# A backbone layer on eight cores: own units and gates in a new order, with slots, steps and sums placed anew

## The chip, the cores and the metric

The kernel runs on all 8 cores of one Trainium2 chip, as one program per core. There is no exchange between the cores: each computes the layer for its own 64 of the 512 latent tokens, and what all tokens need (the gates of the recurrence over 512 latent and 256 context tokens) every core computes for itself. The metric is the time on the device of the slowest core, in microseconds (us). Cores 0 to 3 and 4 to 7 are the two dies.

## The reference, cut to what matters

```python
sh1, sc1, g1, sh2, sc2, g2 = adaln(c, w_ada, b_ada)             # silu(c) @ w_ada: 2048 x 12288
h_lat = modulate(rms_norm(x, norm1_gain), sh1, sc1)             # 512 tokens; the context likewise, 256
lat = jnp.split(h_lat @ w_in, cuts, axis=-1)                    # u, v | q, i, f_fwd, f_bwd, g
a = gelu(u) * (einsum('hts,bnshd->bnthd', w_s, rms_norm(gelu(v))) + b_s)      # 8 heads, chunks of 128
f = lb + (1 - lb) * sigmoid(z);  k = 1 - f                      # gates, both directions, 8 heads
out = hgrn2_chunk_scan(q, k, v, log(f))                         # decayed scores of q and k, times v
y = rms_norm(out_fwd + flip(out_bwd), o_gain) * silu(g)
x = x + g1 * (concat([a, y]) @ w_out)
h = modulate(rms_norm(x, norm2_gain), sh2, sc2)
x = x + g2 * (square(relu(h @ w_ff1)) @ w_ff2)
return rms_norm(x, final_gain)
```

Heads 0 to 3 of the recurrence scan the tokens in raster order, heads 4 to 7 in column order. All numbers are float32, and the weights, some 320 MB for each core, are read from memory once.

## The kernel before

**Units.** The weights of the projections come as units of 512 KB (128 partitions x 1024 numbers). Units 0 to 11 are pairs of gates for the first heads. Units 12 to 95 are the middle stage: 64 own units (eight groups of eight, `OWN_GROUPS`: q, v, v, q, g, g, u, u for the core's own 64 or 128 tokens) and 20 gate units (`gate_units`, two halves for each direction of a head; heads 0 and 1, and the forward direction of heads 2 and 3, are done with the pairs). Units 96 to 111 are the values (`take_values`, 16 units). From there on 288 ring units hold the output projection and the two layers of the MLP.

**Arithmetic.** TensorE takes a gate unit as rounded parts: ScalarE rounds the raw unit into a high half (`hi`, L562), GpSimd subtracts to get the low half (`lo`, L531), and three matmuls (L1395 to L1397) use them. Own units are used raw (L1293, L1373). ScalarE then makes the gate out of its PSUM bank by a sigmoid and a scaling (L647, L651). VectorE prepares a head's decayed keys (`prep_raster`, `prep_column`, from L926 and L946 on), and TensorE makes the head's scores in seven steps (`scores`, L1317 and L1319) and one far part (`far_scores`, L1348); between two steps VectorE merges the last result (L1071, L1074). When a head's far part is done, ScalarE rounds the scores (`keep_scores`, L662, L665) and VectorE keeps the rest (`keep_rest`, L1083, L1086).

**Second adaLN.** The other 128 tiles of the modulation's weights (512 KB each, three slots) are multiplied and summed by VectorE, one instruction a tile (`ada`, L898).

**What sets the order.** `BETWEEN` gives the number of own units ahead of each gate unit. `STEP_AT` gives for each head the unit, and the eighth of it, ahead of which TensorE does each scores step. `PLAN` gives how many adaLN tiles VectorE sums ahead of a head's preparation, behind it, behind each step and at the end; what is left is summed behind `keep_rest(7)`, in the values stage. ScalarE's tasks are hung on gate units by `after`; its queue also issues the loads of units from 24 on (`load_next`, L587), each as soon as the unit that had the slot before is used. The raw slots are one ring of six for gates and own units together (`slot_of`). SyncE's queue issues the adaLN loads (L495) and all others (L485), in order; but for five ring units placed among the last adaLN tiles (`RING_BEHIND`), the ring's loads stand behind the 128th adaLN tile, and several ring slots lie in memory that the adaLN tiles use, so they wait until all 128 are summed:

```python
elif what[0] == "ada":
    sp.wait_ge(ada_summed, 2 * ADA_COLUMNS)
```

## Time and profile before

| what | value |
|---|---|
| median of 3 runs | 1096.09 us (1094.23 to 1097.52) |
| profiled execution | 1098.57 us, of it the span of the slowest core 1096.8 us |
| spans of the cores 0 to 7 | 1085.9, 1083.2, 1094.8, 1091.1, 1078.5, 1092.5, 1085.1, 1096.8 us |
| mean granted TensorE clock | 0.958 to 0.970 of full speed |
| busy on core 7 | PE 899.7 us (82%), DVE 445.8 (41%), ACT 205.0 (19%), POOL 101.3 (9%) |
| moved on core 7 | 321.81 MB, mean 293 GB/s |

PE is TensorE's matmuls, PEld its weight loads, DVE is VectorE, ACT ScalarE, POOL GpSimd and SP SyncE; ACTq and SPq are the DMA queues of ScalarE and SyncE. L898 is line 898 of the kernel. A row of a timeline has the start, the time until the last of its instructions ended, and in brackets how long the engine sat idle before it and what it waited for. The first line of the page names the slowest core, here core 7; rows of another core say so. Core 7 begins the middle stage at 174.07 us, the values at 523.57, and the ring's last unit lands at 1086.04.

### The profile page before, as it was taken

The page shows a single profiled execution, that of the slowest core. Times are in us where ns is not written, and L with a number is a line of the kernel's source. Part 1 is how long each engine was busy: PE and PEld are TensorE (multiplying, and loading weights), DVE is VectorE, ACT ScalarE, POOL GpSimd, SP SyncE. Part 2 cuts the span into 40 slices and gives each one's busy share as a digit, 9 for nine tenths or more (in the row PEclk, how much of TensorE's full clock was granted, in tenths as well). Part 3 has the DMA queues.
Part 4 walks back from the last instruction along what each step waited for, and adds up shares of the span by engine and source line. Part 5 has one row for each costly group of instructions (what it writes and reads, how often), then busy time and mean ns, then how long its engine had stood idle before and what let it go on. Part 6 is the DMA issues. An engine that isn't in the chain of part 4 may idle for free.

```text
span 1096.8 us, 12597 instructions; the slowest of 8 cores (1078.5 to 1096.8 us)
## 1 busy us (share of the span) xinstructions
PE 899.7 (82%) x5060; PEld 525.7 (48%) x5060; DVE 445.8 (41%) x900; ACT 205.0 (19%) x340; POOL 101.3 (9%) x68
## 2 busy tenths in 40 slices
PE   0399999779688989999999999887777776767676
PEld 0167765556466767778899872422212121212121
DVE  4635653867777777877774421300000000000001
ACT  5422332211311303130534210100000000000000
POOL 0213330211202212131000000000000000000000
PEclk9989998899898999999999998899999999999998
DMA  9999999888576786878488999999999999999996
GB/s 286 335 309 312 340 328 302 265 283 252 173 269 230 231 268 220 261 257 278 135 277 289 303 315 332 330 336 329 333 338 326 339 326 336 334 324 338 334 326 234
DMA packets 89098, 321.81 MB, mean 293 GB/s; under 512 B 11728, under 2 KB 11856, under 8 KB 88272
## 3 DMA queue, kind: packets, MB, share of 16 engines
q1 hardware_dynamic: 76368, 274.87, 76.3%
q10 hardware_dynamic: 12672, 46.14, 12.6%
q8 instruction: 40, 0.66, 0.2%
q14 instruction: 18, 0.15, 0.1%
HBM read 320.45 MB, written 0.52 MB: 293 GB/s over the span
## 4 chain that ended last, share of the span: by engine, by line
DMA 38%; PE 28%; DVE 8%; issue 2%; SPq 1%; ACT 0%; DVEq 0%
DMA ring<-in_w_stream 34%; PE bank L1293 5%; DMA ada_w<-in_w_adat 4%; PE bank L1395 3%; DVE ada_w L898 3%; PE bank L1396 2%; PE bank L1397 2%; PE bank L1440 2%; PE bank L1426 2%; PE bank L1441 2%; PE bank L1442 2%; PE bank L1317 2%; PE bank L1456 2%; SPq L485 1%; PE bank L1494 1%
## 5 line engine op out<-in xcount | busy, mean ns | idle before, releaser
L898 DVE SCALAR_TENSOR_TENSOR ada_w<-ada_w,c_row 128x1024 f32<-128x1024 f32 x128 | 166.8, 1315 | 85.4 <-DMA ada_w<-in_w_adat 85.1
L1293 PE MATMUL bank<-ring,hid 128*64 128x512 f32 x512 | 136.5, 622 | 52.7 <-DMA ring<-in_w_stream 52.5
L1293 PE MATMUL bank<-ring,xs 128*64 128x512 f32 x512 | 133.5, 624 | 37.7 <-DMA ring<-in_w_stream 34.3
L531 POOL TENSOR_TENSOR lo<-raw,hi 128x512 fp32r<-128x512 f32 x64 | 101.1, 1599 | 401.1 <-ACT hi L562 401.1
L1395 PE MATMUL bank<-hl,hi 128*128 128x512 f32 x320 | 118.4, 370 | 5.3 <-POOL lo L531 5.3
L1396 PE MATMUL bank<-hl,hi 128*128 128x512 f32 x320 | 112.0, 350 | 0.0
L1397 PE MATMUL bank<-hl,lo 128*128 128x512 f32 x320 | 111.8, 349 | 0.0
L1293 PEld LDWEIGHTS bank<-ring,hid 128*64 128x64 f32 x512 | 26.5, 136 | 156.9 <-DMA ring<-in_w_stream 154.2
L1293 PEld LDWEIGHTS bank<-ring,xs 128*64 128x64 f32 x512 | 29.1, 138 | 129.1 <-DMA ring<-in_w_stream 110.4
L1177 DVE TENSOR_TENSOR hid<-squares 128x256 f32<-128x256 f32 x16 | 6.8, 426 | 191.4 <-ACT squares L712 191.4
L1167 DVE SCALAR_TENSOR_TENSOR x<-bank,mod,x 128x64 f32<-128x64 f32 x16 | 3.4, 278 | 190.3 <-PE bank L1494 190.3
L1395 PEld LDWEIGHTS bank<-hl,hi 128*128 128x128 f32 x320 | 63.2, 197 | 23.1 <-issue 7.0
L705 ACT ACTIVATE turn_in<-bank 128x512 f32<-128x512 f32 x24 | 14.3, 597 | 294.3 <-PE bank L1293 294.3
L1396 PEld LDWEIGHTS bank<-hl,hi 128*128 128x128 f32 x320 | 63.4, 198 | 8.0 <-issue 0.5
L1397 PEld LDWEIGHTS bank<-hl,lo 128*128 128x128 f32 x320 | 63.3, 198 | 7.7
L1230 PE MATMUL bank<-ada_w,cs_wide 128*32 128x256 f32 x512 | 35.4, 415 | 36.9 <-DMA ada_w<-in_w_ada 36.8
L562 ACT ACTIVATE hi<-raw 128x1024 fp32r<-128x1024 f32 x32 | 33.9, 1059 | 165.1 <-DMA raw<-in_w_gates 134.8
L1265 PE MATMUL bank<-hl,hi 128*128 128x512 f32 (+1 forms) x128 | 50.6, 395 | 8.9 <-DVE hl L876 8.9
L1440 PE MATMUL bank<-s_hi,hl 128*128 128x256 f32 x192 | 57.2, 298 | 0.0
L1441 PE MATMUL bank<-s_lo,hl 128*128 128x256 f32 x192 | 54.2, 282 | 0.0
L1442 PE MATMUL bank<-s_hi,hl 128*128 128x256 f32 x192 | 54.2, 282 | 0.0
L1266 PE MATMUL bank<-hl,hi 128*128 128x512 f32 (+1 forms) x128 | 47.9, 374 | 0.0
(180 smaller groups left out, 1154.6 us busy)
## 6 DMA issues: line engine op xcount, KB each, us to landing
ring<-in_w_stream SPq DMA_DIRECT2D x288, 512.0 KB, 18.9
ada_w<-in_w_adat SPq DMA_DIRECT2D x128, 512.0 KB, 6.3
raw<-in_w_stream ACTq DMA_DIRECT2D x68, 512.0 KB, 6.9
ada_w<-in_w_ada SPq DMA_DIRECT2D x64, 512.0 KB, 10.2
raw<-in_w_gates ACTq DMA_DIRECT2D x20, 512.0 KB, 7.0
x_all<-in_xt SPq DMA_DIRECT2D x4, 1536.0 KB, 16.7
raw<-in_w_gates SPq DMA_DIRECT2D x12, 512.0 KB, 13.6
early<-in_w_stream SPq DMA_DIRECT2D x6, 512.0 KB, 12.7
```

Of the source, the lines that this page charges most:

```text
L531: pool.tensor_tensor(lo_of(u)[:, half], raw_of(u)[:, half], hi_of(u)[:, half].bitcast(F32), ALU.subtract).then_inc(lo_done, 1)
L898: dve.scalar_tensor_tensor(w, w, 1.0, c_row[:, half], ALU.mult, ALU.mult, accum_out=sums[:, n:n + 1]).then_inc(ada_summed, 1)
L1230: mm = pe.matmul(B_ADA1[32 * a:32 * a + 32, 0:wide], cs_wide[:, k], ada1_w[n % ADA1_SLOTS][:, at:at + wide], start=(k < 2), stop=(k >= KT ...
L1265: pe.matmul(dst, wh, h_hi[:, kt, t], start=start, stop=False, skip_group_check=True)
L1266: pe.matmul(dst, wh, h_lo[:, kt, t], start=False, stop=False, skip_group_check=True)
L1293: mm = pe.matmul(dst[half * OWN:(half + 1) * OWN, :], src[:, 2 * i + half, 0:OWN], raw_of(u)[:, half * HALF:(half + 1) * HALF], start=firs ...
L1395: pe.matmul(dst, wh, h_hi[:, kt, t], start=(kt == 0), stop=False)
L1396: pe.matmul(dst, wh, h_lo[:, kt, t], start=False, stop=False)
L1397: mm = pe.matmul(dst, wl, h_hi[:, kt, t], start=False, stop=(kt == KT - 1))
L1440: pe.matmul(dst, hh, s_hi[:, g, b], start=(b == 0), stop=False)
L1441: pe.matmul(dst, hh, s_lo[:, g, b], start=False, stop=False)
L1442: mm = pe.matmul(dst, hlow, s_hi[:, g, b], start=False, stop=(b == 5))
```

## The change

The own units are spread evenly between the gate units: group 0 stands ahead of the first two gates, and from there two to four own units ahead of each gate, one at least between most. Gate units take the raw slots 0 and 1 and own units the slots 2 to 5, and ScalarE issues its loads in the order in which their slots come free (`SCALAR_LOADS`). Heads 1 and 3 have their gates in a buffer of their own (`gates_1`, before only head 1), so ScalarE waits less for the preparation before. The places of all steps, of the adaLN sums and of ScalarE's tasks are set anew, and the mixing of the gMLP values moves from the second half of head 4 to the start of head 5.

```diff
 
-BETWEEN = (5, 5, 6, 2, 2, 2, 2, 3, 3, 2, 3, 3, 2, 2, 2, 2, 2, 2, 2, 2, 2)
+BETWEEN = (8, 0, 4, 4, 4, 4, 4, 4, 3, 3, 2, 3, 3, 2, 3, 3, 2, 3, 3, 2)
 
 
 def stream_order():
 
     own = iter([("own", n, i) for n in range(len(OWN_GROUPS)) for i in range(8)])
     gates = iter([("gate", h, d, half) for h in range(2, HEADS) for d in ((0, 1) if h >= RASTER_HEADS else (1,)) for half in range(2)])
-    order = [("pair", i) for i in range(PAIR_UNITS)] + [next(own) for _ in range(8)]
+    order = [("pair", i) for i in range(PAIR_UNITS)]
     for between in BETWEEN:
         order += [next(own) for _ in range(between)]
         order += [gate for gate in (next(gates, None),) if gate]
...
+STEP_AT = {
+    0: [(21, 0), (21, 4), (21, 6), (22, 0), (24, 0), (26, 0), (26, 3), (26, 5)],
+    1: [(30, 0), (31, 4), (31, 6), (32, 0), (34, 0), (36, 1), (36, 3), (36, 5)],
+    2: [(40, 0), (41, 4), (41, 6), (42, 0), (44, 0), (46, 1), (46, 3), (46, 5)],
+    3: [(50, 0), (51, 4), (51, 6), (52, 0), (54, 0), (55, 1), (55, 4), (55, 6)],
+    4: [(61, 0), (62, 7), (65, 0), (66, 2), (66, 5), (67, 0), (70, 1), (70, 3)],
+    5: [(73, 3), (77, 0), (77, 3), (77, 6), (79, 0), (81, 2), (81, 5), (81, 7)],
+    6: [(87, 0), (88, 6), (90, 0), (92, 2), (92, 5), (93, 0), (95, 1), (95, 3)],
+    7: [(97, 0), (98, 0), (98, 1), (99, 0), (99, 1), (100, 0), (100, 1), (101, 0)],
+}
-    (10, 0, 0, (0, 1, 1, 1, 1, 1, 1), 2), (0, 0, 1, (1, 1, 1, 1, 0, 1, 1), 2), (0, 0, 2, (1, 1, 2, 1, 2, 1, 1), 1), (1, 0, 2, (1, 1, 1, 2, 1, 2, 1), 0),
-    (0, 1, 4, (1, 1, 1, 1, 1, 1, 1), 0), (0, 1, 4, (1, 1, 1, 1, 1, 1, 1), 0), (0, 1, 4, (1, 1, 1, 1, 1, 1, 1), 1), (1, 1, 3, (2, 2, 2, 2, 2, 2, 2), 3))
+    (7, 0, 0, (1,) * 7, 1), (0, 0, 1, (1,) * 7, 1), (0, 0, 1, (1,) * 7, 1), (0, 0, 1, (1,) * 7, 1),
+    (2, 1, 3, (1,) * 7, 0), (1, 1, 3, (1,) * 7, 0), (1, 1, 3, (1,) * 7, 0), (1, 1, 3, (2,) * 7, 0))
...
-def ring1_place(u):
-
-    return u if u < PAIR_UNITS else u - EARLY
+OWN_PLACE = {u: i for i, u in enumerate(u for u in OWN_OF if u >= PAIR_UNITS + EARLY)}
 
 
 def slot_of(u):
 
-    return (u - U_VALUES) % 3 + VALUES_SLOT if u >= U_VALUES else ring1_place(u) % RAW1
+    if u >= U_VALUES:
+        return (u - U_VALUES) % 3
+    if u < PAIR_UNITS:
+        return u % RAW1
+    return 2 + OWN_PLACE[u] % 4 if u in OWN_OF else SPLIT_INDEX[u] % 2
...
-
-def ring1_unit(place):
-    return place if place < PAIR_UNITS else place + EARLY
-
-
 
 U_SCALAR = PAIR_UNITS + EARLY + RAW1
+
+SCALAR_LOADS = sorted(range(U_SCALAR, U_OUT), key=user_before)
 
...
-        gates_1 = work("gates_1", 59, [P, 2 * SEQ + CTX])
+        gates_1 = work("gates_1", 65, [P, 2 * SEQ + CTX])
...
-            for u in range(PAIR_UNITS, U_SCALAR):
+
...
 
-            next_load = U_SCALAR
+            next_load = 0
 
             def load_next():
 
                 nonlocal next_load
             def loads_before(end):
 
-                while next_load < U_OUT and user_before(next_load) < end:
...
                 act.wait_ge(unit_used, (PAIR_UNITS - 1 if first_phase else gate_at(h, d, 1)) + 1)
                 if h == 1:
-                    act.wait_ge(unit_used, PAIR_UNITS + EARLY)
+                    act.wait_ge(unit_used, PAIR_UNITS + 3)
                 elif h:
-                    act.wait_ge(prep_done, 1 if h == 2 else h)
+
+                    act.wait_ge(prep_done, h - 1 if h <= RASTER_HEADS else h)
                 elif d == 0:
                     act.wait_ge(lb_ready, 1)
                 fwd, bwd, bwd_ctx = PAIR_BANKS[h] if first_phase else (B_F, B_B, B_CB[:, 0:CTX])
-                if h == 1:
+                if h in (1, 3):
                     pairs = [(gates_1[:, SEQ:2 * SEQ], bwd[:]), (gates_1[:, 2 * SEQ:], bwd_ctx)] if d else [(gates_1[:, 0:SEQ], fwd[:])]
...
-            for n in range(3, 7):
-                own_tasks(n, next_gate(n))
+            def before_hi(end, *task):
+
+                after(SPLIT[SPLIT_INDEX[end] + HI1] - 1, *task)
+
+            def among(u, *task):
+
+                last = max(v for v in SPLIT if v < u)
+                after(SPLIT[SPLIT_INDEX[last] + HI1], *task)
+
+            for h in range(2):
+                for d in range(2):
+                    after(gate_at(2, 1, 0), gate, h, d)
+            own_tasks(0, gate_at(2, 1, 1))
+            for h in (2, 3):
+                before_hi(gate_at(h, 1, 1), gate, h, 0)
+                before_hi(gate_at(h, 1, 1), gate, h, 1)
+            before_hi(gate_at(4, 0, 1), gate, 4, 0)
+            before_hi(gate_at(4, 1, 1), gate, 4, 1)
+            for h in range(3):
+                if h == 2:
+                    among(STEP_AT[h][STEPS][0], gmlp_root)
+                among(STEP_AT[h][STEPS][0], keep_scores, h)
+            for n in range(1, 4):
+                own_tasks(n, SPLIT[SPLIT_INDEX[max(v for v in SPLIT if v < own_end(n))] + HI1])
+            among(STEP_AT[3][STEPS][0], keep_scores, 3)
+            own_tasks(4, gate_at(5, 1, 1))
+            after(gate_at(5, 1, 1), gate, 5, 0)
+            before_hi(gate_at(5, 1, 1), gate, 5, 1)
+            among(STEP_AT[4][STEPS][0], keep_scores, 4)
+            own_tasks(5, gate_at(6, 1, 0))
+            after(gate_at(6, 1, 1), gate, 6, 0)
+            among(STEP_AT[5][STEPS][0], keep_scores, 5)
+            before_hi(gate_at(6, 1, 1), gate, 6, 1)
+            own_tasks(6, gate_at(7, 0, 1))
+            before_hi(gate_at(7, 0, 1), gate, 7, 0)
+            after(gate_at(7, 1, 1), keep_scores, 6)
 
             for u in range(PAIR_UNITS, U_VALUES):
                 if u in SPLIT_INDEX:
-                    loads_before(max(SPLIT[SPLIT_INDEX[u] - HI1], user_before(u) + 1))
+                    loads_before(SPLIT[SPLIT_INDEX[u] - HI1] + 1)
                     hi(u)
                 for task, args in tasks.get(u, ()):
                     task(*args)
-                if u == gate_at(HEADS - 1, 1, 1) + 1:
-                    gate(HEADS - 1, 1)
-                    keep_scores(HEADS - 2)
-
+            gate(HEADS - 1, 1)
             loads_before(U_VALUES)
             keep_turned(0)
...
 
-                if h == 0:
-                    settled()
-                    dve.wait_ge(prep_done, 2)
             for n in TURNED[:-1]:
-                steps.setdefault((next_gate(n), 4) if n else (own_end(0) + 2, 0), []).append((turn_own, (n,)))
 
-            steps.setdefault((gate_at(4, 1, 1), 0), []).insert(0, (mix_values, ()))
```

`BETWEEN` sums to 64 in both, so the units are the same. `PLAN` of before places 110 adaLN tiles ahead of `keep_rest(7)` and that of after 98; 18 and 30 are left behind it. Head 7's own tiles among its steps go from 22 to 19.

TensorE, the first own units of the middle stage and the first gate (early and raw are units in their slots, hl the activations, hi and lo the halves of the gate's weights, own_sb the own group that is turned). Before:

```order
L1293 MATMUL bank<-early_85,chunk 64x512 x2
L1293 MATMUL bank<-raw_59,chunk 64x512 x4
L1373 MATMUL bank<-raw_59,chunk 128x512 x2
L1300 MATMUL bank<-const,own_sb 128x64 x4
L1373 MATMUL bank<-raw_59,chunk 128x512 x8
L1395 MATMUL bank<-hl,hi_60 128x512
L1396 MATMUL bank<-hl,hi_60 128x512
L1397 MATMUL bank<-hl,lo_157 128x512
```

and after:

```order
L1300 MATMUL bank<-early_85,chunk 64x512 x2
L1300 MATMUL bank<-raw_59,chunk 64x512 x4
L1402 MATMUL bank<-hl,hi_60 128x512
L1403 MATMUL bank<-hl,hi_60 128x512
L1404 MATMUL bank<-hl,lo_157 128x512
...
L1402 MATMUL bank<-hl,hi_60 128x256
L1403 MATMUL bank<-hl,hi_60 128x256
L1404 MATMUL bank<-hl,lo_157 128x256
L1307 MATMUL bank<-const,own_sb 128x64 x4
L1402 MATMUL bank<-hl,hi_60 128x512
```

Five units of group 1 (L1373) stood between group 0 and the first gate; now the gate follows at once, and the turn of group 0 (L1307, L1300 before) stands within it.

VectorE, the end of the last head's steps and the sums of adaLN tiles (ada_w) around `keep_rest(7)` (s_lo out of s_hi). Before, where the row of an adaLN sum comes 18 times behind the pair of s_lo:

```order
L1074 COPY_PREDICATED score<-mask,bank 128x256
L898 SCALAR_TENSOR_TENSOR ada_w,ada_sums<-ada_w,c_row 128x1024
L898 SCALAR_TENSOR_TENSOR ada_w,mod_52<-ada_w,c_row 128x1024
L898 SCALAR_TENSOR_TENSOR ada_w,ada_sums<-ada_w,c_row 128x1024
L898 SCALAR_TENSOR_TENSOR ada_w,mod_52<-ada_w,c_row 128x1024
L898 SCALAR_TENSOR_TENSOR ada_w,ada_sums<-ada_w,c_row 128x1024
L1083 TENSOR_TENSOR s_lo<-bank,s_hi 128x2x64
L1086 TENSOR_TENSOR s_lo<-score,s_hi 128x4x64
L898 SCALAR_TENSOR_TENSOR ada_w,mod_52<-ada_w,c_row 128x1024
L898 SCALAR_TENSOR_TENSOR ada_w,ada_sums<-ada_w,c_row 128x1024
```

and after, where it comes 30 times behind it:

```order
L1084 COPY_PREDICATED score<-mask,bank 128x256
L908 SCALAR_TENSOR_TENSOR ada_w,mod_52<-ada_w,c_row 128x1024
L908 SCALAR_TENSOR_TENSOR ada_w,ada_sums<-ada_w,c_row 128x1024
L1084 COPY_PREDICATED score<-mask,bank 128x256
L908 SCALAR_TENSOR_TENSOR ada_w,mod_52<-ada_w,c_row 128x1024
L908 SCALAR_TENSOR_TENSOR ada_w,ada_sums<-ada_w,c_row 128x1024
L1090 TENSOR_TENSOR s_lo<-bank,s_hi 128x2x64
L1093 TENSOR_TENSOR s_lo<-score,s_hi 128x4x64
L908 SCALAR_TENSOR_TENSOR ada_w,mod_52<-ada_w,c_row 128x1024
L908 SCALAR_TENSOR_TENSOR ada_w,ada_sums<-ada_w,c_row 128x1024
L908 SCALAR_TENSOR_TENSOR ada_w,mod_52<-ada_w,c_row 128x1024
```

Three sums have moved from ahead of the pair to behind it, and nine more come from earlier heads.

ScalarE, between two gates (raw is a unit's slot, from w_gates for a gate and from w_stream for an own unit; hi the rounded gate; s_hi the rounded scores). Before:

```order
L587 DMA raw_59<-in_w_gates 128x1024 [waits unit_used]
L562 ACTIVATE hi_60<-raw_59 128x1024 [waits unit_used,raw_landed1]
L587 DMA raw_59<-in_w_stream 128x1024 [waits unit_used] x5
L587 DMA raw_59<-in_w_gates 128x1024 [waits unit_used]
L562 ACTIVATE hi_60<-raw_59 128x1024 [waits unit_used,raw_landed1]
L587 DMA raw_59<-in_w_stream 128x1024 [waits unit_used] x2
```

and after:

```order
L585 DMA raw_59<-in_w_gates 128x1024 [waits unit_used]
L560 ACTIVATE hi_60<-raw_59 128x1024 [waits unit_used,raw_landed1]
L585 DMA raw_59<-in_w_stream 128x1024 [waits unit_used] x4
L661 ACTIVATE s_hi<-bank 128x6x64 [waits far_done]
L585 DMA raw_59<-in_w_gates 128x1024 [waits unit_used]
L560 ACTIVATE hi_60<-raw_59 128x1024 [waits unit_used,raw_landed0]
L585 DMA raw_59<-in_w_stream 128x1024 [waits unit_used] x3
```

A gate's load and the own units' loads alternate as before, but the loads behind a rounding now come in groups of three or four where it was five and two, and the rounding of scores stands right behind such a group.

## Rows read from the trace of the kernel before

**Rows 1.** the page's first line: the slowest core's span, in brackets all cores'

```profile
span 1096.8 us, 12597 instructions; the slowest of 8 cores (1078.5 to 1096.8 us)
```

**Rows 2.** windows by stage: length, busy PE PEld DVE ACT POOL, PEclk, DMA, GB/s

```profile
174.07:357.30 183.23, 154.15 (x685) 103.41 (x686) 125.94 (x275) 38.13 (x53) 30.49 (x18) 0.89 0.78 249
357.30:523.20 165.90, 160.00 (x934) 124.67 (x934) 127.05 (x269) 38.21 (x56) 35.30 (x22) 0.99 0.77 252
523.60:638.20 114.60, 112.44 (x990) 103.94 (x991) 68.67 (x142) 41.54 (x87) 0.00 (x0) 0.99 0.79 255
638.20:1086.10 447.90, 343.45 (x1506) 104.30 (x1504) 24.59 (x70) 25.87 (x54) 0.00 (x0) 0.98 0.99 333
```

**Rows 3.** the chain that ended last, core 7: start, length, what

```profile
1070.02 16.02 DMA ring<-in_w_stream
```

**Rows 4.** timeline of VectorE, core 7: start, length, engine, line, operation

```profile
636.97 1.23 DVE L898 SCALAR_TENSOR_TENSOR ada_w<-ada_w,c_row 128x1024 f32<-128x1024 f32 x1 [2.17 <-DMA ada_w<-in_w_adat]
```

**Rows 5.** the same chain on core 4

```profile
1049.41 18.70 DMA ring<-in_w_stream
```

**Rows 6.** timeline of VectorE, core 4

```profile
616.81 1.22 DVE L898 SCALAR_TENSOR_TENSOR ada_w<-ada_w,c_row 128x1024 f32<-128x1024 f32 x1 [0.20 <-DMA ada_w<-in_w_adat]
```

**Rows 7.** TensorE's waits, 174 to 523 us: total, times, longest us

```profile
PE bank L1319 <- DVE score L1074: 12.3, 4, 6.9
PE bank L1395 <- POOL lo L531: 5.3, 1, 5.3
PE bank L1317 <- DVE score L1074: 4.8, 3, 3.7
```

**Rows 8.** timeline of VectorE: the seventh adaLN tile of the stage

```profile
189.85 1.22 DVE L898 SCALAR_TENSOR_TENSOR ada_w<-ada_w,c_row 128x1024 f32<-128x1024 f32 x1 [3.53 <-DMA ada_w<-in_w_adat]
```

**Rows 9.** timeline of VectorE: first and last piece of two preparations

```profile
234.50 0.42 DVE L946 TENSOR_TENSOR keys<-gates,const 128x256 f32<-128x256 f32 x1
240.53 0.22 DVE L964 TENSOR_TENSOR met<-kq 128x64 f32<-128x64 f32 x1
522.11 0.69 DVE L926 TENSOR_TENSOR gates<-gates,const 128x512 f32<-128x512 f32 x1
532.34 0.69 DVE L1001 TENSOR_TENSOR keys<-keys 128x512 f32<-128x512 f32 x1
```

**Rows 10.** timeline of TensorE: a turn, a gate half, two own units

```profile
184.17 1.00 PE L1300 MATMUL bank<-const,own_sb 128*128 128x64 f32 x8
433.05 0.50 PE L1395 MATMUL bank<-hl,hi 128*128 128x512 f32 x1
441.63 1.94 PE L1293 MATMUL bank<-raw,chunk 128*64 128x512 f32 x8
443.50 1.10 PE L1317 MATMUL bank<-q_t,keys 128*128 128x64 f32 x8
```

**Rows 11.** timeline of VectorE: the start of the values stage's run

```profile
595.41 0.29 DVE L1083 TENSOR_TENSOR s_lo<-bank,s_hi 128x128 fp32r<-128x128 f32 x1 [4.84 <-ACT s_hi L665]
595.95 1.22 DVE L898 SCALAR_TENSOR_TENSOR ada_w<-ada_w,c_row 128x1024 f32<-128x1024 f32 x1
```

**Rows 12.** timeline of TensorE: the first values instruction

```profile
523.57 0.87 PE L1426 MATMUL bank<-const,hl 128*128 128x128 f32 x6 [0.43 <-ACT gates L651]
```

**Rows 13.** adaLN loads (L495), 590 to 632 us, sixteen of them

```profile
DMA to landing us min/median/max: 4.9/5.9/7.7
```

**Rows 14.** timeline of ScalarE: the last value unit's load

```profile
635.05 0.33 ACTq L587 DMA_DIRECT2D raw<-in_w_stream  x1
```

**Rows 15.** adaLN loads (L495), 536.5 to 540 us, three of them

```profile
DMA to landing us min/median/max: 3.4/4.7/4.8
```

**Rows 16.** timeline of ScalarE: the first gate's rounding, and loads behind it

```profile
194.94 1.06 ACT L562 ACTIVATE hi<-raw 128x1024 fp32r<-128x1024 f32 x1 [5.92 <-DMA raw<-in_w_gates]
194.94 2.78 ACTq L587 DMA_DIRECT2D raw<-in_w_stream  x5
```

**Rows 17.** the page's DMA issues: issues, KB each, median us to landing

```profile
raw<-in_w_stream ACTq DMA_DIRECT2D x68, 512.0 KB, 6.9
```

47 lines of the change are left out of this document (10 added, 37 removed).

## The prediction

> **What bounds the kernel now.** I read the spans of the eight cores first: 1078.5 to 1096.8 us [rows 1]; the slowest is core 7, which the page profiles. Next came the busy time by stage, to see which resource each stage is short of. From 174 to 523 us (the middle stage, units 12 to 95) nothing is full: TensorE is busy for 154.15 of 183.23 us and for 160.00 of 165.90, VectorE for some three quarters, the DMA engines for 0.78 and 0.77 [rows 2]. From 638 us the DMA share is 0.99 at 333 GB/s: the ring stage is bound by its loads.
>
> Then the chain of waits: its last long piece is the landing of the last ring unit, at 1070.02 + 16.02 = 1086.04 us [rows 3]. What sets that landing? SyncE's queue is in order, and all 128 adaLN tiles stand ahead of nearly all ring units in it. VectorE sums the last tile at 636.97, done at 638.12 [rows 4]; from there to the last landing 447.9 us pass. On core 4 the last sum starts at 616.81 and ends at 617.96, and the last landing is at 1049.41 + 18.70 = 1068.11 [rows 5, 6]: 450.2 us. So the end stands a fixed 450 us behind the last adaLN sum, 10.7 more follow to the span's end, and what the change is worth is how far it moves that sum. It consists of the middle stage's length and of what is left to sum in the values stage.
>
> **The middle stage.** TensorE's idle time there is 183.23 - 154.15 + 165.90 - 160.00 = 35.0 us [rows 2]; the largest waits are for scores from VectorE, 12.3 us in four, and 5.3 us for the first gate's low half [rows 7]. The granted clock is 0.89 in the first part and 0.99 in the second; 154.15 x 0.89 + 160.00 x 0.99 = 295.6 us is the work at full clock, so slowness costs 314.15 - 295.6 = 18.5 us. The stage thus has 53.5 us over its work, and the work itself is not changed: the same 20 gates, 64 own units and scores of heads 0 to 6, in another order. Nine adaLN sums of 1.22 us leave VectorE's part here (88 for heads 0 to 6 before, 79 after), which makes its preparations no later; nothing is counted for that.
>
> What stays idle after the change, place by place:
> - The first step of head 0 needs its preparation, which now stands behind seven adaLN tiles, not ten. The seventh is summed at 189.85 + 1.22 = 191.07 now [rows 8]. A preparation took from 234.50 to 240.53 + 0.22 = 6.25 us [rows 9]. So it is ready near 197.3, or 198.8 if SyncE's new order of the first twelve units holds that tile up by one landing, some 1.5. TensorE comes there at 174.07 + 8 own units of 0.94 (441.63 to 443.50 is two of them) + one gate of 8.58 (433.05 to 441.63) [rows 10] + a turn of 1.00 (the row at 184.17) = 191.2. I take 6.5 us (6 to 7.6).
> - Group 0's results are read within the gate behind it: 0.75. Head 3's last step behind the mixing: 1.
> - Steps 4.0 and 5.0: the preparation of a column head took from 522.11 to 532.34 + 0.69 = 10.9 us [rows 9], and only about 10.4 us of TensorE's work stand between far 4 and step 5.0. 1.5 (0 to 3) and 2 (0.5 to 4).
> - Own loads that ScalarE issues behind a gate's rounding: 1.5 (0.6 to 5).
>
> Together 13.3 us (6 to 22). The slow clock goes with the idle time: 18.5 us where 29 idled, 0.99 where 6 did. I take 10 (3 to 18). So 53.5 - 23.3 = 30 us are saved; the ends give 13.5 and 44.5. What covers the gates' rounding and their low halves is a gate's own 8.58 us; if that cover goes, the price is rival 2 below.
>
> **The values stage.** It pays for this. Before, 18 adaLN tiles are summed behind keep_rest(7); now 30, the nine and three that stood just ahead of it. That run starts when VectorE has the last head's rounded scores from ScalarE, after a wait of 4.84 us at 595.41; the first tile is at 595.95 [rows 11], 72.4 us behind the stage's start at 523.57 [rows 12]. The steps that start two slots earlier don't move it, as ScalarE's task stays at the same place among the values' units. The 18 took 638.12 - 595.95 = 42.2 us: three, already landed, at 1.22, and 15 at 2.57. VectorE waits for landings there, in three slots, because the tiles take 4.9 to 7.7 us from issue to landing [rows 13] beside the value units that ScalarE loads, the last of them at 635.05 [rows 14], 111.5 us into the stage. Three tiles with little beside them took 3.4 to 4.8 [rows 15]: (4.3 + 1.22) / 3 = 1.84 us a tile.
>
> The new run: three tiles to 76.1 us into the stage, 13.8 tiles at 2.57 while value units are loaded, 13.2 at 1.84 = 24.3, so it ends 135.8 us into the stage, where before it was 638.12 - 523.57 = 114.6: 21.2 later. The ends are 12 x 1.59 = 19 (the ring's own rate: 524,288 bytes at 333 GB/s [rows 2]) and 12 x 2.57 = 31. The stage also starts 1.9 us later behind the middle stage, because the last gate is no longer followed by two own units that hide ScalarE's two passes over it (its wait is 0.43 now [rows 12]). 23 in all, 21 to 33. TensorE's own work there (112.44 of 114.60 us [rows 2]) and what follows it have time until the first ring units land, and cost nothing while the adaLN run is later.
>
> The Trainium skill bears on this price. "DMA: Bandwidth & Descriptors", section "Where 436 GB/s comes from", says that for transfers from HBM the HBM side binds, at about 358 GB/s a core; by that, as an estimate, a tile is 1.46 us, the twelve are 17.6, and the sum would be 3.5 us better. The trace has 255 GB/s in this stage, so here the three slots bind and not the memory, and I keep the measured spacing. The same page, under "Issuing engines are not separate DMA queues", says that loads started by different engines share the same DMA engines and interleave; the trace agrees (4.9 to 7.7 against 3.4 to 4.8 us), and that speaks against the change, since the tiles are moved to where ScalarE loads too.
>
> **The sum.** -30 + 23 = -7 us on the profiled execution, 1098.57 (span 1096.8 and 1.77 around it): 1091.6. That execution lies 2.5 above the median of the runs shown, 1096.09, so on the median it is 1089.
>
> **Rivals.**
> 1. The run stays at 2.57 us a tile to its end: -30 + 31 + 1.9 = +3; or the clock stays slow in all of the first part, 18.5 where 10 was taken: -7 + 8.5 = +1.5. Either is no change that can be told: near 1098. For it: 2.57 has held over 15 tiles. Against it: 13 of the tiles come when no value unit is loaded any more.
> 2. Slower: own units late at each group. Their loads are issued by ScalarE behind a gate's rounding, which waits for that gate's landing (5.92 us at the first gate now; five loads leave at the moment it starts [rows 16]). Three or four loads now leave together while TensorE is in one gate, and must land within its 8.58 us; the median is 6.9 [rows 17]. At the ring's rate the fourth lands 3 x 1.59 = 4.8 us after the first, while TensorE uses them up in 3 x 0.94 = 2.8: 2 us late a group, in ten groups 20 us. It decides once the first of a group takes over 8.6 us. Then the stage gains 10, pays 23, and the time is 1096 + 13 = 1109. A stage that is held by VectorE's preparations at every head, so that the new order does not do what it says, would come out there too.
> 3. The whole gain arrives: the twelve tiles cost nothing, because the 450 us hang on TensorE's start of the values and not on the sums. Then -30 + 1.9 = -28 reach the end: 1068. For it: the largest waits of the middle stage are TensorE's [rows 7], and the chain's long pieces are the ring's landings, not the sums. Against it: cores 7 and 4 keep 448 and 450 us from their own last sums, and the ring waits for the sums by program. "Perfetto Trace Analysis", section "Optimization Strategies" (the Trainium skill), is on this rival's side: it says to keep the matmul engine as highly used as can be, and to mend what makes it wait; no row before shows that TensorE's waits end at the last landing.
>
> **How the numbers follow.** The forecast 0.48, rival 1 0.22, rival 2 0.20, rival 3 0.10. The forecast's own range is 1089 with -9 and +8: 1080 to 1097. For 8 in 10 I reach to half of rival 2 and to part of rival 3: 1076 to 1106. A measurement of this kernel tells 0.3%, 3.3 us, from no change. Faster by more: 0.38 of the forecast, 0.04 of rival 1, 0.10 of rival 3 = 0.52. Within it: 0.09 + 0.11 + 0.02 = 0.22. Slower: 0.01 + 0.07 + 0.18 = 0.26.
>
> **What would show it.** Right: the middle stage is 319 us long where it was 349, with some 13 us idle, 6 of them before head 0's first step, and a clock near 0.94 in its first part; the run behind keep_rest(7) takes 63 us, at 2.6 a tile and below 2 after the last value load; the last ring landing is still 447 to 451 us behind the last sum. Wrong: own units waited for between gates (rival 2), a run of over 70 us (rival 1), or a ring stage that no longer keeps its 450 us from the last sum (rival 3). It would also fail if another core than 7 ends last for a reason of its own, since all was read from cores 7 and 4.

## The result, and the profile after

The changed kernel is slower by 1.1%: its time is 1.0114 times that of the kernel before, with a 95% interval of 1.0059 to 1.0169, some 12 us. Its executions ran 1103.93, 1106.93, 1108.83 and 1115.02 us beside 1094.23 to 1097.52. Executions in which one die ran at a lower clock (two more of the changed kernel, at 1151 and 1153 us) are left out of every ratio, while of the profiles in the table those of deep6kt10, back12 and short9 have some cores at a lower clock. The forecast was 1089, the range 1076 to 1106.

The page's first line of the profiled execution, as [rows 1]:

```profile
span 1105.1 us, 12593 instructions; the slowest of 8 cores (1085.5 to 1105.1 us)
```

The slowest core is now core 2. To compare like with like I read core 7 first, from which the prediction was worked. Its busy time by stage, with the columns of [rows 2] (two parts of the middle stage, the values to the last adaLN sum, the ring):

```profile
174.80:340.00 165.20, 150.71 (x740) 104.99 (x739) 112.58 (x260) 40.44 (x57) 25.22 (x18) 0.94 0.76 261
340.00:499.30 159.30, 151.83 (x878) 116.74 (x878) 124.22 (x268) 34.06 (x49) 31.38 (x20) 0.99 0.78 259
501.60:639.00 137.40, 129.25 (x1122) 116.11 (x1122) 78.47 (x157) 43.45 (x91) 0.00 (x0) 0.98 0.76 245
639.00:1085.60 446.60, 336.18 (x1374) 92.19 (x1374) 24.50 (x72) 23.57 (x48) 0.00 (x0) 0.97 1.00 333
```

TensorE's waits there, with the columns of [rows 7], four of seven rows (two of the others are for steps, 2.1 and 2.0 us):

```profile
PE bank L1326 <- POOL lo L529: 10.8, 1, 10.8
PE bank L1307 <- ACT own_sb L599: 3.4, 1, 3.4
PE bank L1300 <- DMA raw<-in_w_stream: 1.8, 2, 1.5
PE bank L1326 <- DVE score L1084: 1.4, 1, 1.4
```

The middle stage ends at 499.3 us and not at 523.1. TensorE idles in it for 165.20 - 150.71 + 159.30 - 151.83 = 22.0 us, where it was 35.0. The values stage gives all of that back: the last adaLN sum is again near 639 us, and the ring keeps its distance. VectorE's rows on core 7, as [rows 4] and [rows 11], and the last ring landing in the chain, as [rows 3]:

```profile
573.36 0.29 DVE L1090 TENSOR_TENSOR s_lo<-bank,s_hi 128x128 fp32r<-128x128 f32 x1 [18.00 <-ACT s_hi L664]
573.90 1.22 DVE L908 SCALAR_TENSOR_TENSOR ada_w<-ada_w,c_row 128x1024 f32<-128x1024 f32 x1
637.78 1.22 DVE L908 SCALAR_TENSOR_TENSOR ada_w<-ada_w,c_row 128x1024 f32<-128x1024 f32 x1 [1.46 <-DMA ada_w<-in_w_adat]
```

```profile
1069.01 16.05 DMA ring<-in_w_stream
```

The run of 30 sums takes 638.94 - 573.90 = 65.0 us, and ahead of it VectorE stands idle for 18.0 us, where it was 4.84. Core 7 alone ends 1.5 us earlier than before (1095.3 to 1096.8), but cores 1, 2, 3 and 4 end 7.6 to 11.8 us later.

So the rest goes by means over the eight cores of a profile, since any one core scatters. The middle stage runs from TensorE's first own unit to the end of unit 95; "to the run" is from the values' start to keep_rest(7); "last sum" is the end of the last adaLN sum behind the middle stage's end; "ring" is from there to the start of TensorE's last matmuls on the last ring unit. Two numbers are two profiles; a ratio is that of a kernel's runs to those of the kernel before, with its interval; one time is a single run.

| kernel | tiles, heads 0 to 6 / run | middle stage | to the run | the run | last sum | ring | time |
|---|---|---|---|---|---|---|---|
| before | 88 / 18 | 341.0, 340.2 | 72.4, 71.4 | 40.9, 40.6 | 113.7, 112.4 | 450.3, 450.1 | 1 |
| changed | 79 / 30 | 321.8 | 71.8 | 66.4 | 140.5 | 447.9 | 1.0114 (1.0059 to 1.0169) |
| before30 | 79 / 30 | 325.6 | 72.2 | 67.6 | 140.2 | 447.5 | 1105.4 us |
| back12 | 88 / 18 | 349.2, 348.5 | 72.0, 72.2 | 40.2, 40.5 | 114.5, 115.0 | 450.2, 449.8 | 1.0111 (1.0087 to 1.0135) |
| dummy9 | 79 / 30 | 327.4 | 71.8 | 66.5 | 140.7 | 447.5 | 1106.3 us |
| short9 | 88 / 18 | 351.0, 348.4 | 74.0, 71.2 | 41.1, 40.3 | 117.4, 113.8 | 449.3, 450.7 | 1121, 1102 us |
| prep0 | 79 / 30 | 320.0 | 71.7 | 66.6 | 140.6 | 448.0 | 1098.9 us |
| fill6 | 79 / 24 | 328.5 | 71.4 | 57.0 | 130.7 | 448.6 | 1.0013 (0.9993 to 1.0033) |
| kt10 | 79 / 30 | 326.1 | 59.6 | 69.1 | 131.0 | 447.7 | 1094.7 us |
| deep6 | 79 / 30 | 327.2 | 71.4 | 55.8 | 129.4 | 452.9 | 1099.5 us |
| deep6kt10 | 79 / 30 | 329.2 | 58.9 | 56.2 | 117.4 | 455.5 | 0.9931 (0.9895 to 0.9968) |
| oldorder | 79 / 30 | 327.2 | 58.8 | 56.5 | 115.8 | 454.8 | 0.9940 (0.9912 to 0.9968) |
| best | 79 / 27 | 319.9 | 58.3 | 52.5 | 113.1 | 455.8 | 0.9872 (0.9844 to 0.9901) |
| best39 | 70 / 36 | 315.4 | 58.7 | 69.2 | 130.2 | 452.9 | 0.9938 (0.9917 to 0.9959) |

Changed, fill6, kt10 and deep6 have one and the same middle stage: 321.8 to 328.5, 325.9 on their mean.

### The profile page after: what moved, and what is told of

Read it like the earlier page. It is cut to its first block, busy times and chain, and to the rows that moved or that the text cites. A ratio compares the mean times of both kernels' runs of the same rounds, so it can differ in the third digit from the quotient of the medians.

```text
span 1105.1 us, 12593 instructions; the slowest of 8 cores (1085.5 to 1105.1 us)
## 1 busy us (share of the span) xinstructions
PE 895.3 (81%) x5060; PEld 517.6 (47%) x5060; DVE 440.0 (40%) x900; ACT 205.5 (19%) x340; POOL 98.9 (9%) x68
## 4 chain that ended last, share of the span: by engine, by line
DMA 49%; PE 36%; DVE 8%; SPq 3%; issue 2%; ACT 1%; POOL 0%; DVEq 0%; ACTq 0%
DMA ring<-in_w_stream 34%; DMA ada_w<-in_w_ada 7%; DMA ada_w<-in_w_adat 6%; PE bank L1300 6%; PE bank L1402 4%; PE bank L1403 4%; PE bank L1404 4%; SPq L482 3%; DVE ada_w L908 2%; PE bank L1433 2%; PE bank L1380 2%; PE bank L1324 2%; PE bank L1237 2%; DMA raw<-in_w_gates 2%; PE bank L1272 1%
## 5 line engine op out<-in xcount | busy, mean ns | idle before, releaser
L908 DVE SCALAR_TENSOR_TENSOR ada_w<-ada_w,c_row 128x1024 f32<-128x1024 f32 x128 | 161.2, 1271 | 70.5 <-DMA ada_w<-in_w_adat 70.3
L1300 PE MATMUL bank<-ring,hid 128*64 128x512 f32 x512 | 139.1, 636 | 51.3 <-DMA ring<-in_w_stream 50.5
L1300 PE MATMUL bank<-ring,xs 128*64 128x512 f32 x512 | 134.3, 626 | 38.5 <-DMA ring<-in_w_stream 34.8
L529 POOL TENSOR_TENSOR lo<-raw,hi 128x512 fp32r<-128x512 f32 x64 | 98.7, 1563 | 388.2 <-ACT hi L560 388.2
L1402 PE MATMUL bank<-hl,hi 128*128 128x512 f32 x320 | 117.1, 366 | 0.0
L1403 PE MATMUL bank<-hl,hi 128*128 128x512 f32 x320 | 110.1, 344 | 0.0
L1300 PEld LDWEIGHTS bank<-ring,hid 128*64 128x64 f32 x512 | 27.7, 139 | 157.0 <-DMA ring<-in_w_stream 150.0
L1300 PEld LDWEIGHTS bank<-ring,xs 128*64 128x64 f32 x512 | 29.0, 139 | 130.9 <-DMA ring<-in_w_stream 112.1
L1402 PEld LDWEIGHTS bank<-hl,hi 128*128 128x128 f32 x320 | 62.0, 194 | 22.6 <-issue 13.8
L1403 PEld LDWEIGHTS bank<-hl,hi 128*128 128x128 f32 x320 | 62.1, 194 | 7.8 <-issue 0.7
L1272 PE MATMUL bank<-hl,hi 128*128 128x512 f32 (+1 forms) x128 | 50.0, 390 | 9.4 <-DVE hl L886 9.4
L1300 PE MATMUL bank<-ring,mix_t 128*64 128x512 f32 x128 | 35.4, 647 | 23.8 <-DMA ring<-in_w_stream 23.4
```

The lines of the kernel that those rows point to most:

```text
L529: pool.tensor_tensor(lo_of(u)[:, half], raw_of(u)[:, half], hi_of(u)[:, half].bitcast(F32), ALU.subtract).then_inc(lo_done, 1)
L908: dve.scalar_tensor_tensor(w, w, 1.0, c_row[:, half], ALU.mult, ALU.mult, accum_out=sums[:, n:n + 1]).then_inc(ada_summed, 1)
L1272: pe.matmul(dst, wh, h_hi[:, kt, t], start=start, stop=False, skip_group_check=True)
L1300: mm = pe.matmul(dst[half * OWN:(half + 1) * OWN, :], src[:, 2 * i + half, 0:OWN], raw_of(u)[:, half * HALF:(half + 1) * HALF], start=firs ...
L1402: pe.matmul(dst, wh, h_hi[:, kt, t], start=(kt == 0), stop=False)
L1403: pe.matmul(dst, wh, h_lo[:, kt, t], start=False, stop=False)
```

## The experiments

**The order or the number of tiles?** The change does two things at once: it moves work, and it takes nine adaLN tiles out of the middle stage. before30 has the second alone, back12 the first alone.

```diff
 # before30: the kernel before, PLAN alone
-    (10, 0, 0, (0, 1, 1, 1, 1, 1, 1), 2), ...  (0, 0, 2, (1, 1, 2, 1, 2, 1, 1), 1), (1, 0, 2, ..., 0), ... (1, 1, 3, (2, ...), 3)
+    (10, 0, 0, (0, 0, 0, 0, 1, 1, 1), 2), ...  (0, 0, 1, (1,) * 7, 1), (0, 0, 1, (1,) * 7, 1), ... (1, 1, 3, (2, ...), 0)
 # back12: the changed kernel, PLAN alone (heads 0, 2 and 3: +3 each; end of head 7: +3)
-    (7, 0, 0, (1,) * 7, 1), ...  (0, 0, 1, (1,) * 7, 1), (0, 0, 1, (1,) * 7, 1), ... (1, 1, 3, (2,) * 7, 0)
+    (7, 0, 0, (1, 1, 1, 2, 1, 2, 1), 2), ...  (0, 0, 2, (1, 1, 2, 1, 2, 1, 1), 1), (0, 0, 2, ..., 1), ... (1, 1, 3, (2,) * 7, 3)
```

> The kernel before with only its numbers of adaLN sums changed: nine fewer among heads 0, 2 and 3, none at the end of head 7, 30 behind keep_rest(7). Order, slots, steps and tasks as before. It measures the price of the twelve by itself. Theory (the order makes the middle stage shorter, the sums don't): the middle stage ends at 510 to 515 on the mean, the last sum is 135 to 141 us behind it where it was 113.7, and the slowest core is at 1112 to 1124. Rival (the sums make it shorter): the middle stage ends at 500 to 506, and the slowest core is at 1100 to 1112.

> The changed kernel with the twelve tiles put back: nine among heads 0, 2 and 3 (88 for heads 0 to 6, as before the change), three ahead of keep_rest(7), 18 behind it. Order, slots, steps and tasks stay changed. Theory (the middle stage is shorter because of the order, and VectorE has room for nine sums): it ends at 496 to 500 on the mean of the cores (before 514.6, changed 495.7), the last sum is 112 to 116 us behind it, and the slowest core comes out at 1078 to 1086. Rival (the middle stage is shorter because nine sums of 1.22 us were taken off VectorE, which holds it): it ends 9 to 14 us later than in the changed kernel, at 505 to 510, and the slowest core is at 1088 to 1096.

Both theories fall, and the rivals go further than I had put them. The old order with 79 tiles has a middle stage of 325.6 us, 15 less than with 88, and its time, 1105.4, is that of the changed kernel; the new order with 88 tiles has 349, some 23 more than with 79, and 8 more than the old order with as many. In other words: at 79 tiles both orders take 326 us, and the change's whole gain in the middle stage is that of the nine tiles.

> The kernel before, unchanged, profiled once more. All readings of its middle stage rest on one execution (341.0 us on the mean of eight cores, 330 to 349). Theory (88 tiles make it 15 us longer than 79 do, in either order): 337 to 345. Rival (that execution was a slow one, and the two orders and counts lie in one scatter of 322 to 341): under 333.

> The kernel with the twelve put back into the changed order, once more: its first profile had 349.2 us for the middle stage, but two of its cores at a lower clock. Theory: 340 to 350 on cores at a clock over 0.96. Rival (the low clock made it long): under 333.

The repeats agree: 340.2 for the kernel before, and in the repeat of back12 the three cores at a clock of 0.96 or more (0, 1 and 3) took 345 to 352 us. before_again also shows how a core's rank changes: core 4, the fastest of the eight before, is its slowest, at 1089.6.

oldorder asks the same beside a better values stage (below): it differs from deep6kt10 only in the middle stage's order, with its slots, places and tasks.

> The order, slots, steps of heads 0 to 6 and tasks of the kernel before, with the 79 and 30 adaLN sums of the change and the values stage of the combined kernel (six adaLN slots from head 7's steps on, head 7's steps and ScalarE's rounding of its scores at the same places). Against the combined kernel only the middle stage's order differs. Theory (the number of tiles makes the middle stage short, the order nothing): it is 322 to 329 us long on the mean, the last sum 116 to 121 us behind its end, and the time is that of the combined kernel within 0.4%: 1084 to 1093. Rival (the new order is worth part of the gain beside the new values stage): the middle stage is 333 us or more, the time 1096 or more.

327.2 and 0.9940 against 329.2 and 0.9931: the same, within the scatter of single profiles. The order is worth nothing that can be told.

**Why does a tile in the middle stage cost so much?** Nine sums are 11 us of VectorE's time, and 15 to 23 are lost. dummy9 puts nine VectorE instructions without a load at the places where back12 has its extra sums (`EXTRA`).

```diff
...
+                for _ in range(EXTRA.get(key, 0)):
+                    dve.tensor_reduce(stat[:, extra_next[0]:extra_next[0] + 1], c_row[:, 0], AX.X, ALU.add)
+                    extra_next[0] += 1
```

> The changed kernel with nine extra VectorE instructions (a sum over 1024 numbers that are there already, result unused, some 1.1 us each) at the nine places where the twelve-put-back kernel had its nine extra adaLN sums. No load hangs on them, and 30 tiles stay behind keep_rest(7). In means over the cores the middle stage is 321.8 us long in the changed kernel and 349.2 with the twelve put back. Theory (VectorE's own time holds the middle stage: a step's merge stands behind every sum): 9 x 1.1 = 10 us longer or more, 331 to 345. Rival (a sum holds VectorE by the landing of its tile, not by its own time): 320 to 327.

The nine are there in the trace of core 2 (count, busy us, mean ns):

```profile
L914 DVE TENSOR_REDUCE stat<-c_row 128x1 f32<-128x1024 f32 x9 | 10.9, 1208 | 0.0
```

and the stage is 327.4 us long, 1.5 more than the mean of the four profiles without them and inside their scatter of 321.8 to 328.5, where back12 has 349. So the rival holds: VectorE's own time costs here little or nothing. short9 then takes back12 with its nine sums, and lets their loads bring an eighth of the tile (`SHORT`); the other seven eighths are left out.

```diff
...
+                part = slice(0, P if m in SHORT else UNIT)
-                sp.dma_start(ada_w[:, m % ADA_SLOTS], w_adat[m]).then_inc(...)
+                sp.dma_start(ada_w[:, m % ADA_SLOTS, part], w_adat[m][:, part]).then_inc(...)
```

> The kernel with the twelve put back, where the loads of its nine extra tiles bring only one eighth of the tile (128 of 1024 columns, so the sums over the rest are of what lay there); VectorE's instructions and their waits are the same 88. The middle stage was 349.2 us long with whole loads, and 326 without the nine (four profiles of the changed order: 321.8 to 328.5). Theory (the nine hold VectorE by the time their data take to land): 324 to 336. Rival (it is the turn of the slots and of VectorE's queue, however large the load): 341 to 352.

> The kernel with the twelve put back and one eighth of the load for its nine extra tiles (sums over the rest are of what lay there), once more: in its first profile six of eight cores were at clocks of 0.92 to 0.95, and the two others had 329 and 344 us. Theory (the landing of the nine holds VectorE): 324 to 336 on cores at a clock over 0.96. Rival (the turn of the slots and of VectorE's queue holds it, whatever the load): 341 to 352.

351.0 and 348.4, and 341 to 353 on the repeat's five cores at a clock over 0.96 (0 to 3 and 5): my theory of the nine tiles' own size fell. In the first profile core 2 had 329 at a clock of 0.97, which I can't explain. Where core 3 of the repeat loses its time shows what holds it. VectorE, from the end of head 0's steps to head 1's preparation (L959):

```profile
221.54 2.23 DVE L911 SCALAR_TENSOR_TENSOR ada_w<-ada_w,c_row 128x1024 f32<-128x1024 f32 x1
227.51 1.23 DVE L911 SCALAR_TENSOR_TENSOR ada_w<-ada_w,c_row 128x1024 f32<-128x1024 f32 x1 [3.73 <-DMA ada_w<-in_w_adat]
232.26 1.23 DVE L911 SCALAR_TENSOR_TENSOR ada_w<-ada_w,c_row 128x1024 f32<-128x1024 f32 x1 [3.52 <-DMA ada_w<-in_w_adat]
233.41 0.42 DVE L959 TENSOR_TENSOR keys<-gates,const 128x256 f32<-128x256 f32 x1
```

and ScalarE a little earlier, and TensorE at head 1's first step:

```profile
217.13 2.47 ACTq L588 DMA_DIRECT2D raw<-in_w_stream  x4
241.86 0.45 PE L1329 MATMUL bank<-q_t,met 128*64 128x64 f32 x2 [6.65 <-issue]
```

The same place in dummy9, on the same core:

```profile
223.79 1.21 DVE L914 TENSOR_REDUCE stat<-c_row 128x1 f32<-128x1024 f32 x1
226.87 0.42 DVE L963 TENSOR_TENSOR keys<-gates,const 128x256 f32<-128x256 f32 x1 [1.88 <-PE bank L1362]
235.10 0.33 PE L1333 MATMUL bank<-q_t,met 128*64 128x64 f32 x2
```

With one sum more between the last step and the preparation, and two more among the steps, VectorE has used up the three tiles that lay ready, and waits twice, 3.73 and 3.52 us, for tiles whose loads went out behind four own units that ScalarE issued at 217.13. Head 1's preparation starts at 233.41 where it was 226.87, and TensorE, which did not wait here, waits 6.65 us. The first of the two tiles is whole; the second is a short one, of 64 KB, and it is late all the same. SyncE's loads issued from 219 to 222 us on this core (KB each, us from issue to landing), where ws and bs are the gMLP's weights and biases, which stand in SyncE's queue between the two tiles:

```profile
ada_w<-in_w_adat SPq DMA_DIRECT2D x1, 512.0 KB, 8.3
ws<-in_ws_t SPq DMA_DIRECT2D x1, 256.0 KB, 9.7
bs<-in_bs_row SPq DMA_DIRECT2D x1, 256.0 KB, 10.4
ada_w<-in_w_adat SPq DMA_DIRECT2D x1, 64.0 KB, 10.6
```

An earlier short tile on the same core, issued at 206.3 us, landed within 1.9 us. So a tile's own size decides little, and what was issued ahead of it a lot. In dummy9 the tiles behind the four own units take 9.5 to 11.0 us to land on this core too, and nobody waits for them, since VectorE is at the preparation meanwhile.

On this core 10 of the 17 us between dummy9 and the repeat of short9 are lost here, and most of the others from gate unit 46 to 62. The means over cores say the same of whole tiles. In the nine profiled cores of back12 and its repeat with a clock of 0.96 or more, TensorE reaches gate unit 31, ahead of which head 1's first step stands, 9 to 10 us later than in the four profiles of the same order with 79 tiles, unit 46 11 to 14, unit 51 18 to 20 and unit 62 23 us later, and behind that nothing more is lost. In the old order, over all cores of before and before_again against before30 and oldorder, it is 3 us at unit 38, 9 at 47, 13 at 54 and 14 at 58, and then no more.

**The first wait.** TensorE waits 10.8 us for head 0's first step on core 7, where the prediction had 6.5. The seventh tile, as [rows 8], the preparation's first and last piece, as [rows 9], and the step (its row names GpSimd's lo, but the last to end ahead of it is the preparation, at 203.67):

```profile
194.24 1.23 DVE L908 SCALAR_TENSOR_TENSOR ada_w<-ada_w,c_row 128x1024 f32<-128x1024 f32 x1 [3.39 <-DMA ada_w<-in_w_adat]
195.39 0.42 DVE L956 TENSOR_TENSOR keys<-gates,const 128x256 f32<-128x256 f32 x1
203.44 0.23 DVE L974 TENSOR_TENSOR met<-kq 128x64 f32<-128x64 f32 x1
203.76 0.45 PE L1326 MATMUL bank<-q_t,met 128*64 128x64 f32 x2 [10.82 <-POOL lo L529]
```

prep0 puts four of the seven tiles behind it.

```diff
-    (7, 0, 0, (1,) * 7, 1), (0, 0, 1, (1,) * 7, 1), ...
+    (3, 0, 0, (1, 2, 2, 1, 2, 2, 1), 1), (0, 0, 1, (1,) * 7, 1), ...
```

> The changed kernel with three adaLN sums ahead of head 0's preparation where there were seven; the four stand among its steps. TensorE waits 10.8 to 11.1 us ahead of head 0's first step in the changed kernel. Theory (that wait is the preparation standing behind the landing of the seventh tile): the preparation starts some 8 us earlier, the wait falls to 2 to 6 us, and the middle stage is 5 to 9 us shorter than 321.8 on the mean. Rival (the middle stage is held by the number of sums in it, wherever they stand): the wait goes, but the steps of head 0 wait by as much, and the stage is 319 to 325 long.

The step on core 7 and the preparation ahead of it:

```profile
184.13 0.42 DVE L956 TENSOR_TENSOR keys<-gates,const 128x256 f32<-128x256 f32 x1 [15.63 <-ACT q_t L607]
190.54 0.30 PE L1326 MATMUL bank<-q_t,met 128*64 128x64 f32 x2 [0.58 <-issue]
```

The wait is gone, and the stage is 320.0 us long: 6 under the mean of the four profiles without the edit, but only 2 under that of the changed kernel, against which the theory had 5 to 9, and so within the rival's 319 to 325. On the means TensorE is 12 us earlier at gate unit 26 than in those four, and at unit 31 only 5: the four tiles that moved are used up among head 0's steps, and VectorE waits for the next ones ahead of head 1's preparation. On core 7:

```profile
219.14 1.23 DVE L908 SCALAR_TENSOR_TENSOR ada_w<-ada_w,c_row 128x1024 f32<-128x1024 f32 x1 [4.30 <-DMA ada_w<-in_w_adat]
223.32 1.23 DVE L908 SCALAR_TENSOR_TENSOR ada_w<-ada_w,c_row 128x1024 f32<-128x1024 f32 x1 [2.81 <-DMA ada_w<-in_w_adat]
```

**The price at the end.** fill6 puts six tiles into the 17 us in which VectorE stands idle ahead of keep_rest(7); kt10 closes that hole from the other side; deep6 leaves the hole and gives the adaLN tiles three more slots from the middle of head 7's steps on, in raw slots that are free by then.

```diff
 # fill6
-    (2, 1, 3, (1,) * 7, 0), ... (1, 1, 3, (2,) * 7, 0))
+    (2, 1, 3, (1,) * 7, 0), ... (1, 1, 3, (2,) * 7, 6))
 # kt10
-                if kt == 13:
+                if kt == 10:
                     keep_scores(HEADS - 1)
 # deep6
-RING_BEHIND = {4: 1, 7: 1, 10: 1, 13: 1, 16: 1}
+RING_BEHIND = {4: 1, 7: 1}
+DEEP = PLACES.index(("level", HEADS - 1, 3))
+def ada_slot(m):
+    k = (m - DEEP) % 6
+    return m % ADA_SLOTS if m < DEEP else 3 + k if k < 3 else (DEEP + k) % ADA_SLOTS
 ...
-                    sp.wait_ge(ada_summed, m - ADA_SLOTS + 1)
+                    sp.wait_ge(ada_summed, ada_before(m) + 1)
```

> The changed kernel with six adaLN tiles put ahead of keep_rest(7) (30 left behind it become 24), nothing else. Means over the eight cores of the changed kernel's profiled execution: the middle stage ends at 495.7 us, the last adaLN sum is 140.5 us behind that, and VectorE idles for 17 us ahead of keep_rest(7), waiting for ScalarE's rounded scores. Theory (the run is priced by when it starts, and the idle 17 us are the loss): the six are summed in the hole, the wait falls from 17 us to 1 to 4, the run is six tiles shorter at its late spacing of 1.85 to 2.4 us a tile, so the last sum comes 11 to 14 us earlier, at 127 to 130 behind the middle stage, and the slowest core's time falls by as much, from about 1108 to about 1096. Rival (the memory is shared, and the six only take bandwidth from the value units that TensorE waits for): the last sum moves by under 4 us, or the values stage grows by what is won. The middle stage stays at 495.7 within 3 in both.

> The changed kernel with ScalarE's rounding of the last head's scores three value blocks earlier (after the 11th block where it was after the 14th), nothing else. Theory (the hole is ScalarE's place in the order, as the last head's scores have been done since some 17 us): keep_rest(7) comes 9 to 13 us earlier, the wait ahead of it falls to 4 to 8 us, and the last sum comes 9 to 13 us earlier less what more of the run lies beside value loads, so 6 to 12. Rival (the scores themselves are late, and keep_rest(7) would wait for TensorE's far part instead): keep_rest(7) moves by under 4 us.

> The changed kernel with six slots for adaLN tiles from the middle of head 7's steps on (three raw slots, free by then, are added; the three ring units that were loaded early into them come later). The run behind keep_rest(7) takes 66.4 us for 30 tiles in the changed kernel. Theory (three slots bind the run, not the memory): six tiles are there when it starts, 15 follow at 2.2 us beside the value loads and 9 at 1.6: 52 to 56 us; the last ring landing comes 5 to 10 us earlier than 588.4 behind the middle stage's end (140.5 + 447.9), as the three ring units give back some 5. Rival (memory binds the run): 63 us or more.

> Both: ScalarE's rounding of the last head's scores three blocks earlier, and six adaLN slots from the middle of head 7's steps. By itself the first put the last sum 131.0 us behind the middle stage's end, from 140.5. If the two add up (the hole and the slots are separate losses): the last sum 117 to 122 behind it, the mean span near 1081, and the slowest core's time 1083 to 1091, against 1093.6 for the kernel before. If they don't (the memory binds once the hole is closed): 127 or more, and 1092 or more.

The last sum comes 9.8, 9.5, 11.1 and 23.1 us earlier behind the middle stage, which is what was expected of the last three, so the hole and the slots are two separate losses and add up. (fill6 is one short of its 11, as VectorE waits for tiles in the hole too, 4.27 us for one of the six on core 7; and its middle stage, which it does not change, ended 4.7 us later than in the changed kernel's profile, where 3 was allowed: that is the scatter of one profile.) VectorE's waits in the values stage on core 7 for the tiles and for ScalarE's rounding (total, times, longest us), of the changed kernel:

```profile
DVE ada_w L908 <- DMA ada_w<-in_w_adat: 29.6, 22, 3.2
DVE s_lo L1090 <- ACT s_hi L664: 18.0, 1, 18.0
```

of kt10:

```profile
DVE ada_w L908 <- DMA ada_w<-in_w_adat: 37.7, 29, 4.0
DVE s_lo L1090 <- ACT s_hi L664: 4.2, 1, 4.2
```

and of deep6, where the slots in raw have a row of their own:

```profile
DVE s_lo L1114 <- ACT s_hi L688: 18.1, 1, 18.1
DVE ada_w L932 <- DMA ada_w<-in_w_adat: 12.2, 11, 2.4
DVE raw L932 <- DMA raw<-in_w_adat: 9.3, 9, 2.4
```

In kt10 the wait for ScalarE is 4.2 us and no longer 18.0, and the tiles are waited for as long as ever, 37.7 us, as more of the run now lies beside value loads (the last of them lands at 619.2 us, the run goes from 560.9 to 630.3); in deep6 it is the other way round, 12.2 + 9.3 = 21.5 us for tiles and 18.1 for ScalarE. The ring gives back some of it in deep6 (452.9 where 447.9 stood), since three of its units come later.

**A version that beats both.** best joins kt10, deep6 and prep0, with three tiles ahead of keep_rest(7); best39 takes nine more tiles out of the middle stage.

> The combined kernel (new order, rounding of the last head's scores three blocks earlier, six adaLN slots in the values stage) with three adaLN sums ahead of head 0's preparation where there were seven, and three ahead of keep_rest(7), 27 behind it. Theory: head 0's wait of 11 us goes, the middle stage comes to 316 to 322 us, VectorE's wait of 5.5 us ahead of keep_rest(7) is filled, the last sum is 112 to 117 behind the middle stage: 1078 to 1086 us, under the combined kernel by 3 to 8 and under the kernel before by 8 to 16. Rival (the memory's total sets the end): no change against the combined kernel, 1086 to 1091.

> As the kernel beside it, with nine more adaLN tiles taken out of heads 2 to 6 and put behind keep_rest(7). Theory (a tile in the middle stage costs 1.7 us there, as 15.4 us for nine showed in the old order, and one at the end of the run 1.6): the middle stage 9 to 15 us shorter, at 303 to 311, the last sum 13 to 17 us later behind it, and the time the same within 4 us. Rival (TensorE's own work is the floor by now): the middle stage shortens by under 6 us, and the time is 8 to 13 us longer.

best is 0.9872 of the kernel before, 1079 us. Its stages on its slowest core, core 4:

```profile
170.00:340.00 170.00, 155.75 (x759) 109.77 (x759) 115.14 (x261) 40.68 (x58) 26.84 (x18) 0.95 0.80 262
340.00:492.00 152.00, 145.84 (x844) 111.56 (x843) 124.50 (x266) 33.56 (x48) 31.25 (x20) 0.99 0.76 259
495.00:605.00 110.00, 105.55 (x927) 97.64 (x926) 74.69 (x150) 42.18 (x86) 0.00 (x0) 0.98 0.82 272
605.00:1063.00 458.00, 348.36 (x1562) 109.15 (x1560) 28.28 (x76) 27.05 (x57) 0.00 (x0) 0.99 1.00 333
```

The values stage now moves 272 GB/s where core 7 of the changed kernel had 245. best39 goes to its rival: nine tiles fewer shorten the middle stage by 4.5 us only, and the last sum comes 17 us later. By the ratios it costs 0.0066 x 1094 = 7 us, a little under the rival's 8 to 13. That TensorE is busy for 155.75 + 145.84 of the 322 us of best's middle stage already fits this, but was not tested by itself.

## Why the prediction was wrong

- **The end's distance from the last sum: right.** 447.9 us on the mean of the changed kernel, 446.6 to 451.2 on the eight cores; core 7 keeps 446.1 from 638.94 to the landing at 1085.06.
- **The middle stage: the step that failed.** "So 53.5 - 23.3 = 30 us are saved" puts TensorE's idle time down to the order of its work, and of the nine sums that leave it says "nothing is counted for that". The runs show the reverse: the nine tiles are worth 15 us in the old order, and the new order with the old number of tiles is 8 us longer. The waits for scores in [rows 7] show it, if they are followed one engine further. This is the longest of them, 6.9 us, in the trace of the kernel before: TensorE's step, and ahead of it VectorE's merge (L1074) with the sums in its queue:

```profile
287.36 1.23 DVE L898 SCALAR_TENSOR_TENSOR ada_w<-ada_w,c_row 128x1024 f32<-128x1024 f32 x1 [3.28 <-DMA ada_w<-in_w_adat]
293.61 1.23 DVE L898 SCALAR_TENSOR_TENSOR ada_w<-ada_w,c_row 128x1024 f32<-128x1024 f32 x1 [4.20 <-DMA ada_w<-in_w_adat]
298.70 0.21 DVE L1074 COPY_PREDICATED score<-mask,bank 64x64 f32<-64x64 uint8 x1
299.06 0.44 PE L1319 MATMUL bank<-met 128*64 128x64 f32 x2 [6.91 <-DVE score L1074]
```

  VectorE waited 3.28 and 4.20 us for adaLN tiles just ahead of that merge. The table of waits names the last releaser, the score, and not what held VectorE; I read the one and did not follow the other. Two rows of the same trace say it. The chain that ended last, which the prediction read only at its end, runs through the second tile's load, 12.34 us from issue to landing; and from 174 to 523 us VectorE waits for tiles 19 times, 56.3 us in all:

```profile
281.25 12.34 DMA ada_w<-in_w_adat
DVE ada_w L898 <- DMA ada_w<-in_w_adat: 56.3, 19, 13.7
```

- **Its size: from an extreme core.** Core 7 did lose 24.5 us, for 30 forecast; of the 5.5 missing 4.3 are the first step, whose seventh tile was summed 4.4 us later (194.24 for 189.85) and whose preparation took 8.3 us for 6.25. The clock's loss was forecast at 10 and is 150.71 x 0.06 + 151.83 x 0.01 = 10.6. But core 7's stage had been the longest of the eight, 349.1 us against 341.0 on their mean; on the mean 19 are saved in this profile and 15 by the four profiles of the same stage. (The lower end of the 13.3 us, 6, is under the sum of its terms' own lower ends, some 9; nothing hung on it.) A slowest core is slow by chance in part, and the change does not inherit that: its own slowest core is another.
- **The price: right in kind, too small.** 23 forecast, 26.8 on the mean (24.6 on core 7). The 1.9 us at the stage's start are there to the tenth: its wait, as [rows 12], is 2.30 where it was 0.43.

```profile
501.63 0.77 PE L1433 MATMUL bank<-const,hl 128*128 128x128 f32 x5 [2.30 <-ACT gates L650]
```

  The run was forecast at 135.8 - 72.4 = 63.4 us and takes 66.4. On core 2, of the 27 sums behind the first three the first, the 18th and the last:

```profile
581.17 1.23 DVE L908 SCALAR_TENSOR_TENSOR ada_w<-ada_w,c_row 128x1024 f32<-128x1024 f32 x1 [1.64 <-DMA ada_w<-in_w_adat]
624.21 1.23 DVE L908 SCALAR_TENSOR_TENSOR ada_w<-ada_w,c_row 128x1024 f32<-128x1024 f32 x1 [2.78 <-DMA ada_w<-in_w_adat]
642.11 1.23 DVE L908 SCALAR_TENSOR_TENSOR ada_w<-ada_w,c_row 128x1024 f32<-128x1024 f32 x1 [1.48 <-DMA ada_w<-in_w_adat]
```

  That is 43.04 / 17 = 2.53 us a tile and then 17.90 / 9 = 1.99: the two spacings, 2.57 and 1.84, were near, but 17 tiles fell under the first where 13.8 were forecast, since I ended it at the last value unit's issue and not at its landing (615.1 and 623.0 us here). The larger omission is that VectorE's idle time ahead of keep_rest(7) grew from 4.84 to 18.0 us, when head 7's steps came two slots earlier and ScalarE's task stayed where it was. I wrote that the steps "don't move" the run and took that to be neutral; it was room for six tiles, and fill6, which uses it, is back at the time of the kernel before (1.0013).
- **The slots and not the memory: right.** Six slots took the run from 66.4 to 55.8 us with the same 30 tiles, which is 1.86 us a tile on the mean: the number of slots decides. In the ring stage, where 0.99 to 1.00 of the DMA time is taken, 333 GB/s is what a core gets, 1.57 us a unit of the same size. With three slots the twelve tiles made the run 66.4 - 40.9 = 25.5 us longer. The estimate from the Trainium skill ("DMA: Bandwidth & Descriptors", section "Where 436 GB/s comes from"), 17.6 us for twelve tiles, is 7.9 us under that.
- **The sum.** With the means: -19 and +26.8 and -2.4 for the ring, or +5.4, near the mean span's own step of 5.8 (1088.5 to 1094.3); with 15 for 19 it is +9. The slowest of eight cores, by the ratio, +6 to +19.
- **The rivals.** Rival 2's time, 1109, is nearly the one measured, but that is luck: own units that were late cost TensorE 1.8 us on core 7, not 20 (its waits in the middle stage, as [rows 7]). Its last sentence, a stage held by VectorE so that the new order does not do what it says, is the nearest to what happened. Rival 1, a run at the slow spacing to its end, is half true: 17 tiles instead of 13.8. Rival 3, the whole gain at the end, is out: TensorE's idle time in the middle stage of core 7 fell by 13 us, and the kernel's time rose. The rule beside it (the Trainium skill, "Perfetto Trace Analysis", section "Optimization Strategies") is to keep the matmul engine busy and to mend what makes it wait; in this case the trace speaks for the second half, as what made TensorE wait was VectorE, and VectorE waited for its tiles.

What stays open is why the new order is some 8 us more sensitive to the nine tiles with the places that I gave them; other places were not tried. What each head's share of the 15 to 23 us waits for was followed to its tiles only at head 1, on the core shown, and not at the others.

## What to carry to other kernels

A change that moves work and also moves load off a stage must be split before it is priced: run the new numbers alone in the old order first; here they were the whole effect on the middle stage. Read a gain from the mean of all cores (or of two profiles), not from the slowest one, whose stage is in part long by chance. And when one chain of small loads in few slots runs through all stages, every instruction that waits for such a load holds up what stands behind it on its engine, as the 3.28 and 4.20 us ahead of a merge did here: look for the places where the engine waits anyway and put the loads there, and for memory that is free to make the queue deeper.

## What was not expected of the hardware

VectorE's nine extra instructions of 1.2 us each cost the stage 1.5 us against the mean of four profiles, which is within their scatter, though VectorE was three quarters busy, while nine tiles with an eighth of the load cost as much as whole ones. Neither the engine's time nor the tile's own bytes counted: a load of 64 KB landed in 1.9 us at one place, and in 10.6 us where four own units and the gMLP's loads had been issued ahead of it. And the cores of one program trade places: the fastest core of one execution of the kernel before (1078.5 us) was the slowest of another (1089.6).
